# A transformer step on eight cores: another place for the new keys, other steps for attention's transposes and for one tile's norm

## The diff under test

Three parts. The normalised keys of the prompts, in float32, are written, copied to kT and stored to DRAM from another place: for key head 0 the third buffer of the rope ring (t1c), for key head 1 the last third of the mask table's tile, in place of the arena's places 0 and 1 of the exponentials. The transposes of a long item that stands ahead of a short one are placed one step after their scaling; all others stay two steps after. The last two of eight chunks of tile 2's norm (multiply by the reciprocal root, then scale and shift) move from step 18 to step 19.

```diff
@@ qk_items, s2 (keys of tile 2)
-                        bP = A["b_P"]
-                        kn32 = A["P"][:, hd * 1024:(hd + 1) * 1024].bitcast(F32)
-                        ub = [bP[2 * hd], bP[2 * hd + 1]]
+                        kn32, kb_ = (maskt[:].rearrange("p a n -> p (a n)")[:, 1024:1536], b_early[2]) if hd else A["t1_ring"].items[2]
+                        ub = [kb_]
                         stt(kn32, ps[:, bk, :], qknt[:, 1:2], rq, ALU.mult, ALU.mult, [b_ps[bk], b_const] + rqb, ub)
                         cp("act", A["kT"][:, hd, 1536:2048], kn32, ub, [A["b_kT"][hd][3]])
                         S.dma("sp", o_nkT[hd], kn32, reads=ub, chan=A["b_scr"][hd])
@@ attention_steps
         assert not short
+        for it, nxt in zip(items, items[1:]):
+            it["soon"] = "pair" in nxt
@@ PV_part
-                        late.append((pos[0], F_part(it, a)))
+                        late.append((pos[0] + (1 if it.get("soon") else 2), F_part(it, a)))
@@ F_due
-                while late and (n == 0 or late[0][0] + 2 <= n):
+                while late and (n == 0 or late[0][0] <= n):
                     late.pop(0)[1]()
@@ after NX is filled with the norms of tiles 1 and 2
+    NX[19] = NX[18][4:]
+    NX[18] = NX[18][:4]
+
     def rebank():
```

## What the kernel has to compute

```python
# layer 0, context (prompt) tokens: keys are outputs too
qp, kp, vp = attn_qkv(hp, attn_w_qkv[j], attn_q_norm[j], attn_k_norm[j], False)
op = block_attention(qp, kp, vp) @ attn_w_o[j]
new_k.append(kp)
new_v.append(vp)
# layer 0, latent tokens: 512 cached keys + 1024 own keys, one softmax
qs, ks_, vs = attn_qkv(hs, attn_w_qkv[j], attn_q_norm[j], attn_k_norm[j], True)
k_all = jnp.concatenate([cache_k[:, j].astype(ks_.dtype), ks_], axis=1)
v_all = jnp.concatenate([cache_v[:, j].astype(vs.dtype), vs], axis=1)
os_ = block_attention(qs, k_all, v_all) @ attn_w_o[j]
```

## The kernel as it stood

| | before |
|---|---|
| time, median of 3 runs | 1350.31 us (1347.38 to 1475.27) |
| profiled execution | 1343.92 us, span of its slowest core 1342.3 us |
| cores of the profiled execution | 1334.5 to 1342.3 us |
| TensorE matmul busy | 1230.5 us (92%) |
| VectorE, ScalarE, GpSimd busy | 738.1 (55%), 551.9 (41%), 154.9 us (12%) |
| DMA | 99.19 MB, mean 74 GB/s |

### Its profile

How to read it: one execution, slowest core, us unless ns; L and a number is a source line. 1 busy time by engine, 2 the same in 40 slices (tenths; PEclk the granted TensorE clock), 3 DMA queues, 4 the chain that set the end, 5 groups by cost and what they waited for, 6 DMA issues and landing times.

```text
span 1342.3 us, 21996 instructions; the slowest of 8 cores (1334.5 to 1342.3 us)
## 1 busy us (share of the span) xinstructions
PE 1230.5 (92%) x7570; PEld 643.5 (48%) x7570; DVE 738.1 (55%) x1257; ACT 551.9 (41%) x829; POOL 154.9 (12%) x248
## 2 busy tenths in 40 slices
PE   2678789999999999997999999998999999999997
PEld 1234367654444444443455656555444444444445
DVE  3356233347566556663575546373664666655646
ACT  1477789846311221112464645454562111121133
POOL 3144100000000000000003232323000000000000
PEclk9978989999999999998999999999999999999998
DMA  9941823503551444556311313223234331331104
GB/s 175 231 84 32 142 48 64 94 3 70 123 94 33 67 71 83 87 102 103 55 32 21 91 41 71 67 46 75 51 64 85 73 63 33 62 62 33 32 16 173
DMA packets 20700, 99.19 MB, mean 74 GB/s; under 512 B 3184, under 2 KB 6256, under 8 KB 10992
## 3 DMA queue, kind: packets, MB, share of 16 engines
q0 software_dynamic: 11696, 75.01, 32.2%
q1 hardware_dynamic: 8896, 22.77, 5.0%
HBM read 161.24 MB, written 11.53 MB: 129 GB/s over the span
## 4 chain that ended last, share of the span: by engine, by line
PE 78%; DVE 7%; DMA 6%; ACT 5%; issue 4%; POOL 0%; DVEq 0%; ACTq 0%; SPq 0%; POOLq 0%
PE ps L296 77%; DMA xT<-xin 2%; ACT arena L307 2%; DVE tmr L311 2%; DVE arena L311 2%; DMA wsl<-wqkv 2%; PE ps L299 1%; DMA nkT<-arena 1%; ACT hT L307 1%; DVE xT L320 1%; DMA wsl<-w 1%; DVE rsr L311 1%; ACT rsr L307 1%; DVE arena L320 1%; DVE smallt L826 0%
## 5 line engine op out<-in xcount | busy, mean ns | idle before, releaser
L296 PE MATMUL ps<-hT,wsl 128*128 128x512 bf16 x2544 | 578.8, 382 | 14.9 <-ACT hT L307 7.0
L307 ACT ACTIVATE arena<-ps 128x512 f32<-128x512 f32 (+1 forms) x328 | 249.3, 772 | 484.9 <-PE ps L296 462.4
L296 PE MATMUL ps<-arena,wsl 128*128 128x512 bf16 (+1 forms) x1920 | 408.4, 369 | 8.3 <-DMA wsl<-w 4.8
L296 PEld LDWEIGHTS ps<-hT,wsl 128*128 128x128 bf16 x2544 | 247.7, 98 | 306.8 <-issue 29.0
L320 DVE SCALAR_TENSOR_TENSOR xT<-ps,modT,xT 128x512 f32<-128x512 f32 (+1 forms) x392 | 284.4, 737 | 103.4 <-PE ps L296 81.2
L296 PEld LDWEIGHTS ps<-arena,wsl 128*128 128x128 bf16 x1920 | 184.5, 99 | 203.5 <-issue 14.2
L311 DVE TENSOR_TENSOR arena<-arena 128x512 bf16<-128x512 f32 x192 | 132.7, 692 | 206.3 <-ACT arena L307 204.4
L296 PE MATMUL ps<-arena 128*128 128x129 bf16 (+2 forms) x1296 | 145.3, 260 | 19.8 <-ACT arena L307 8.9
L296 PEld LDWEIGHTS ps<-arena 128*128 128x128 bf16 x1296 | 94.9, 99 | 51.9 <-issue 27.5
L296 PE MATMUL ps<-scT,wsl 128*128 128x2 bf16 x768 | 99.6, 165 | 19.8 <-DMA wsl<-w_mod 17.4
L307 ACT ACTIVATE hT<-xT 128x512 bf16<-128x512 f32 (+1 forms) x98 | 56.3, 589 | 91.4 <-DVE xT L320 81.2
(11 more groups left out here) (92 smaller groups left out, 663.3 us busy)
## 6 DMA issues: line engine op xcount, KB each, us to landing
wsl<-w POOLq DMA_DIRECT2D x32, 1024.0 KB, 9.8
wsl<-w_mod POOLq DMA_DIRECT2D x24, 1024.0 KB, 10.6
wsl<-wr POOLq DMA_DIRECT2D x8, 1024.0 KB, 9.7
xT<-xin SPq DMA_DIRECT2D x3, 2048.0 KB, 19.6
yT<-xT SPq DMA_DIRECT2D x8, 512.0 KB, 3.3
wsl<-wqkv POOLq DMA_DIRECT2D x3, 1024.0 KB, 24.5
ns<-rsr SPq DMA_DIRECT2D x11, 256.0 KB, 4.9
wsl<-wo POOLq DMA_DIRECT2D x2, 1024.0 KB, 9.7
```

The source lines that it names most:

```text
L296: return S.op("pe", lambda: nc.tensor.matmul(out, lhsT, rhs, start=start, stop=stop), r, w, inc)
L307: return S.op("act", lambda: nc.scalar.activation(out=out, in_=in_, func=func, **kw), r, w)
```

## Measured

The edit saved 0.83% of the run time.

| | before | after |
|---|---|---|
| time, median of the fast runs (of all) | 1347.98 us (1349.14) | 1337.36 us (1337.36) |
| ratio, 95% interval | | 0.9917 [0.9897, 0.9936] |
| profiled execution, slowest core | 1342.3 us | 1334.6 us |
| spans of its cores | 1334.5 to 1342.3 us | 1328.1 to 1334.6 us |

The account below looks back on a forecast made before the run. The prediction took TensorE together with ScalarE to bound the kernel where the change acts; 8 us (keys), 1.5 (norm) and 0 (transposes) made about 9.5 us, from 1350.3 to 1340.5 us, range 1333 to 1347.

Parts of the forecast that it names:

- Its size: Attention: the exponentials' wait for the store of the prompt keys goes, 6 us, plus 2 us of TensorE's clock; 8 us.
- The transposes: Attention's long items: two waits of about 0.4 us replace one of 0.87 us; 0 us, give or take 2.
- The norm of tile 2: Third tile's norm: two multiplies moved one step on shorten TensorE's wait by 1.3 us, perhaps some low clock; 1.5 us.
- The sum: Whole kernel: about 9.5 us gained and kept, as dense TensorE work follows attention; from 1350.3 to 1340.5 us.
- The way to the other side: Transposes stall TensorE 0.8 us more per period, third tile's projection waits 3 us, 3 of the 8 us remain; 1357 us.

## Afterwards

### Why the prediction was right

**The main cause: the exponentials no longer wait for a store.** The normalised prompt keys lay, for their store to DRAM, in two of the twelve places into which the attention's exponentials write. The ninth exponential had to wait until the store had landed: ScalarE idled 6.01 us for it. Moving the keys alone took the kernel from 1344.9 to 1336.8 us. Leaving the store out and keeping the place gave the same (1336.1 beside 1343.6 us, one execution of each), and using the two places two exponentials later took away a part of ScalarE's wait (3.3 to 5.1 us in all on four cores, which had been 5.8 to 7.0).

Below, times of a part are read as stretches between events on VectorE that all these kernels have, as medians of the eight cores of one execution: from the first multiply of tile 2's norm to the first of the 48 reciprocals that scale the attention's results (it holds the norm), from the first to the third reciprocal (it holds the wait for the store), and from the third to the last (it holds the transposes).

**Its size** was forecast as 8 us: 6 of wait and 2 of TensorE's clock. The stretch shows 8.5 (14.33 to 5.87 us). The split was a little off. ScalarE waited twice for the store on the slowest core, 6.01 and then 1.02 us for the second key head, and the forecast had counted the first only. The remaining 1.4 us are a difference and not a measured wait; they go with the low clock behind the wait. In the windows view of the kernel before (window: us, busy us of PE, PEld, DVE, ACT, POOL with counts, granted clock, DMA share, GB/s):

```profile
165.00:168.00 3.00, 0.00 (x0) 0.00 (x0) 0.00 (x0) 0.00 (x0) 0.00 (x0) 1.00 1.04 233
168.00:171.00 3.00, 1.01 (x4) 0.48 (x5) 0.00 (x0) 1.16 (x2) 0.00 (x0) 0.63 0.53 147
171.00:174.00 3.00, 3.00 (x21) 2.12 (x20) 0.29 (x1) 2.66 (x3) 0.00 (x0) 0.50 0.00 0
174.00:177.00 3.00, 3.00 (x26) 2.09 (x25) 0.89 (x3) 1.98 (x3) 0.00 (x0) 0.73 0.03 5
```

TensorE idled until 169.99, and then worked at the lower of its two levels (1.2 of 2.4 GHz, granted clock 0.50) until 175.6 us. After the change:

```profile
165.00:168.00 3.00, 3.00 (x34) 2.07 (x33) 0.89 (x3) 3.00 (x4) 0.00 (x0) 1.00 0.98 214
168.00:171.00 3.00, 2.48 (x29) 1.66 (x28) 0.89 (x3) 3.00 (x4) 0.00 (x0) 1.00 0.65 171
171.00:174.00 3.00, 2.84 (x31) 1.74 (x28) 0.82 (x3) 2.32 (x4) 0.00 (x0) 1.00 0.00 0
```

TensorE has no long idle time there and the clock is at full. The Trainium skill, "TensorE: Matmul & The Clock Gate", section "What's actually happening", says that the clock is gated to the lower level by how busy the array has been, and that activity releases it. This trace agrees: 0.50 behind 5.9 us of idling, 1.00 again after TensorE had been busy, and 1.00 in the same windows where the idling is gone.

How much of the loss is wait and how much is clock differs from core to core, and with it the gain. In the kernel before, ScalarE waited 5.8 to 8.2 us for the store, but the stretch was from 12.9 us (core 7) to 16.7 us (core 5) with nearly the same wait on both, 5.87 and 6.09 us. On core 7 the clock was back at full at some 171.4 us; on core 5 TensorE stood still a second time, 1.23 us until 171.00, and still had the low clock five microseconds later:

```profile
167.00:171.00 4.00, 2.09 (x13) 1.33 (x13) 0.29 (x1) 1.70 (x3) 0.00 (x0) 0.50 0.21 66
171.00:176.00 5.00, 5.00 (x30) 3.33 (x30) 0.83 (x3) 3.27 (x4) 0.00 (x0) 0.50 0.01 3
```

In the profiled executions of two other kernels with the keys in the old place (only the transposes moved, only the norm split) the stretch was 13.73 and 12.83 us on the median. So the 8.5 us are those of one execution; moving the keys is worth 7.0 to 8.5 us in this stretch by the three.

**The transposes** were forecast at 0 us, give or take 2, because two waits of about 0.4 us would replace one of 0.87 us. The mechanism was right and the sum close: the waits are 0.49 and 0.38 us, a period goes from 14.20 to 14.32 us, and the attention's stretch gets 0.9 us longer, alone (103.95 us) as with the rest (103.95). The kernel with the transposes alone moved took 1345.4 us beside 1344.9, a ratio of 1.0003 [0.9992, 1.0015]. The reason is the order of the work on TensorE. One step after the scaling began there are only two score matmuls to cover the reciprocal and the multiply on VectorE, and transposes that aren't ready hold all that stands behind them. Only the second half's bank is needed at once. With that half alone placed early (and the rest of the change as it is), the period is 13.83 us and the stretch 99.7 us: the change left some 4 us there, by the stretch; the timed runs don't tell the two kernels apart.

**The norm of tile 2** was forecast at 1.5 us and gave 0.7 to 0.8; with the norm split alone it gave 0.7. This is the term that was sized wrong. TensorE's wait fell by 1.2 us (3.53 to 2.33), near the 1.3 forecast, but the two chunks that come a step later then held the next projection for 0.53 us. The forecast named this and took nothing off for it, since its 1.5 us are more than the 1.3 us alone; and the low clock behind the wait, from which it hoped for some gain, gave some 0.1 us beyond the 0.67 us of the waits.

**The sum** was 9.5 us. (Taken from 1350.3 us it gives 1340.8; the forecast wrote 1340.5.) The three stretches give 8.4 us (8.5 + 0.8 - 0.9); the timed runs give 10.6 by the medians, in an interval from 8.6 to 13.9. The ratios of the three parts timed alone multiply to 0.9932 (0.9939 x 1.0003 x 0.9990), which lies in the interval of the whole, 0.9897 to 0.9936. The 2.2 us between the stretches and the medians lie in none of the three parts' stretches, and no run here gives them a cause. The forecast also started from 1350.3 us, where the kernel before had a median of 1348.0 us in this group of runs and 1344.9 in the other; so the forecast time is near for the mechanism's sake, but how near it is, 3 us, is within what such groups differ by.

**The way to the other side**, 1357 us with the transposes stalling TensorE 0.8 us more in each period, the projection waiting 3 us and the clock holding back most of the gain, asked for three misfortunes at once; they came out as 0.12 us a period, 0.53 us and none.

### What to carry to other kernels

When a small output is stored from a buffer that other work will overwrite, look at who overwrites it next, not at how small the store is: two stores of 256 KB cost 7.0 to 8.5 us here, because they held the ninth exponential and with it TensorE, and then the clock. When work on an in-order engine is pulled forward to free a resource, pull forward only the piece whose resource is needed next, and count how much independent work is left ahead of it to cover its inputs. Where parts of a change are worth less than the timed runs can tell apart, stretches between events that both kernels have tell them apart: the attention's stretch was 103.0 to 103.3 us in all five kernels in which its transposes hadn't been touched, and 103.95 us in both with them early. Where a wait for a transfer lies in the stretch this fails; with the same code that stretch was 12.8, 13.7 and 14.3 us.

### What was not expected of the hardware

The two stores of 256 KB took 12.4 us on the median from issue to landing before, and 11.2 and 12.6 us after on the slowest core, when nothing waited for them. In the view of the DMA issues of the kernel before (tiles, queue, count, size, us to landing) they stand beside other stores of the same size:

```profile
ns<-rsr SPq DMA_DIRECT2D x11, 256.0 KB, 4.9
yT<-xT SPq DMA_DIRECT2D x8, 256.0 KB, 2.2
nkT<-arena SPq DMA_DIRECT2D x2, 256.0 KB, 12.4
```

The DMA engines were busy all that time, mostly with weights: their share was 1.04 from 156 to 162 us and 0.97 from 162 to 169, and from 130 to 170 us the queue that loads the weights moved 4.19 of 5.25 MB. That the weights are what slows such a store was not tried.

The loss varied over the cores of one execution, the stretch from the first to the third reciprocal being 12.9 to 16.7 us in the kernel before and 5.87 to 5.93 us after the change. Between the cores at its two ends only 0.2 of the 3.8 us were the wait (5.87 and 6.09 us); the rest lies behind it, where TensorE's clock was at 0.50 until some 171.4 us on the one and 176.3 us on the other.
